# A streaming encoder layer on eight cores: the tiles that only a core's own frames need move out of the projection and into the slots of the delta rule

**Profile.** How to read it: one execution, slowest core, us unless ns; L and a number is a source line. 1 busy time by engine, 2 the same in 40 slices (tenths; PEclk the granted TensorE clock), 3 DMA queues, 4 the chain that set the end, 5 groups by cost and what they waited for, 6 DMA issues and landing times. The chain is left out here.

```text
span 1163.4 us, 15691 instructions; the slowest of 8 cores (1144.0 to 1163.4 us)
## 1 busy us (share of the span) xinstructions
PE 1037.9 (89%) x6284; PEld 906.8 (78%) x6284; DVE 524.8 (45%) x996; ACT 315.2 (27%) x777; POOL 186.3 (16%) x117
## 2 busy tenths in 40 slices
PE   5989999999999999999955888888998759999896
PEld 4757888888888888888844877887888648886895
DVE  5874123444433333344214677777665672222112
ACT  5731021211111111111014355545542342222001
POOL 4630000000000000000013444444212250000000
PEclk9989999999999999999977889998999779999998
DMA  6338333343444333423465643522110741000682
GB/s 219 126 90 236 93 94 93 93 132 109 122 136 134 97 93 93 132 93 110 138 160 126 178 83 95 140 66 66 39 37 1 172 145 77 1 1 1 228 295 59
DMA packets 75367, 128.02 MB, mean 110 GB/s; under 512 B 17792, under 2 KB 50624, under 8 KB 72992
## 3 DMA queue, kind: packets, MB, share of 16 engines
q1 hardware_dynamic: 63680, 114.04, 35.0%
q10 hardware_dynamic: 11616, 12.99, 3.1%
HBM read 110.71 MB, written 15.20 MB: 108 GB/s over the span
## 5 line engine op out<-in xcount | busy, mean ns | idle before, releaser
L495 PE MATMUL proj_acc<-proj_hn_hi,proj_w_hi 128*128 128x512 f32 (+1 forms) x672 | 266.4, 396 | 20.2 <-DVE proj_w_lo L385 13.5
L495 PE MATMUL proj_acc<-proj_hn_lo,proj_w_hi 128*128 128x512 f32 (+1 forms) x672 | 264.2, 393 | 0.0
L495 PE MATMUL proj_acc<-proj_hn_hi,proj_w_lo 128*128 128x512 f32 (+1 forms) x672 | 263.9, 393 | 0.0
L385 DVE TENSOR_TENSOR proj_w_lo<-proj_w_raw,proj_w_hi 128x512 fp32r<-128x512 f32 (+1 forms) x84 | 71.0, 853 | 245.1 <-ACT proj_w_hi L328 245.1
L495 PEld LDWEIGHTS proj_acc<-proj_hn_hi,proj_w_hi 128*128 128x128 f32 (+1 forms) x672 | 126.1, 188 | 50.5 <-issue 15.5
L495 PEld LDWEIGHTS proj_acc<-proj_hn_hi,proj_w_lo 128*128 128x128 f32 (+1 forms) x672 | 126.0, 188 | 28.6 <-issue 0.9
L495 PEld LDWEIGHTS proj_acc<-proj_hn_lo,proj_w_hi 128*128 128x128 f32 (+1 forms) x672 | 126.1, 188 | 27.5 <-issue 0.8
L328 ACT CAST proj_w_hi<-proj_w_raw 128x512 fp32r<-128x512 f32 (+1 forms) x84 | 50.5, 611 | 270.1 <-PE proj_acc L495 211.9
L539 PEld LDWEIGHTS proj_acc<-proj_hn_own,proj_w_raw 128*128 128x128 f32 x832 | 100.5, 195 | 4.5 <-issue 3.2
L539 PE MATMUL proj_acc<-proj_hn_own,proj_w_raw 128*128 128x133 f32 (+1 forms) x832 | 101.2, 283 | 3.0 <-DMA proj_w_raw<-in_w_tiles 3.0
L311 POOL COPY proj_tails<-proj_region 128x3 f32<-128x3 f32 x24 | 4.5, 186 | 491.4 <-DVE proj_region L418 491.4
(11 more groups left out here) (290 smaller groups left out, 1567.0 us busy)
## 6 DMA issues: line engine op xcount, KB each, us to landing
proj_w_raw<-in_w_tiles SPq DMA_DIRECT2D x96, 512.0 KB, 8.2
mixo_ring<-in_w_out_tiles SPq DMA_DIRECT2D x14, 1024.0 KB, 6.7
proj_region<-in_xT SPq DMA_DIRECT2D x16, 512.0 KB, 4.3
gdn_Lrep<-scratch_blocks SPq DMA_DIRECT2D x16, 512.0 KB
scratch_k<-proj_act_out ACTq DMA_DIRECT2D x8, 512.0 KB, 8.2
scratch_v<-proj_act_out ACTq DMA_DIRECT2D x8, 512.0 KB, 7.1
gdn_kv<-scratch_k SPq DMA_DIRECT2D x8, 512.0 KB, 6.3
gdn_kv<-scratch_v SPq DMA_DIRECT2D x8, 512.0 KB, 7.8
```

Source lines behind the costliest of these rows:

```text
L385: DVE.done(dve.tensor_tensor(w_lo[:, i % SPLIT, :, 0:n], raw_quarter(t, q)[:, :, 0:n], w_hi[:, i % SPLIT, :, 0:n].bitcast(F32), ALU.subtract),
L495: last = pe.matmul(acc_of(t, c)[0:n, :], w[:, i, k % QK, 0:n], h[:, k, cut(c)], start=(k == 0 and j == 0), stop=(k == KT - 1 and j == 2))
```

**Starting point.**

| what | value |
|---|---|
| median of 3 runs | 1163.3 us (1162.12 to 1165.14) |
| profiled execution, span of the slowest core | 1163.4 us (cores 1144.0 to 1163.4) |
| TensorE matmul busy | 1037.9 us, 89% |
| VectorE, ScalarE, GpSimd busy | 524.8, 315.2, 186.3 us |
| HBM read, written | 110.71 MB, 15.20 MB |
| TensorE clock granted, mean of the slowest core | 0.949 |

**Reference program.**

```python
hproj = rmsnorm(x, ln_in_w) @ w_in
qkv, z_g, b_g, a_g, cq, ckv, kr, z_m = jnp.split(hproj, points, axis=-1)
qkv, new_conv = causal_short_conv(qkv, conv_buf, w_conv)      # 4 taps, then silu
q, k, v = jnp.split(qkv, ...)                                 # q, k: l2norm
beta = sigmoid(b_g);  g = -exp(a_log) * softplus(a_g + dt_bias)
o_g, new_ssm = gated_delta_rule(q, k, v, g, beta, ssm0)       # a scan over blocks
o_g = rmsnorm(o_g, gdn_norm_w) * silu(z_g)
qm = rmsnorm(cq, q_norm_w) @ w_q_up;  c_kv = rmsnorm(ckv, kv_norm_w)
o_m = mla_attend(absorbed qm, rope, c_kv, k_rope) @ w_uv * silu(z_m)
y = x + concat([o_g, o_m]) @ w_out
```

**Modification.** Three edits. First, the projection keeps only the 21 whole tiles, with the other two ckv tiles last. The normalised own frames and the ring of raw weights outlive it, and one VectorE operation scales the own frames. Second, the 28 tiles become 448 steps of `fill`, one matrix product each, put at named places of the slots: 192 in slots -2 and -1, then 48 or 32 in each of slots 0 to 5. They accumulate in one PSUM bank of up to three tiles; ScalarE copies cq, z_g and z_m out of it, VectorE convolves q from it, and nothing goes through DRAM. Seven single banks are left to the delta rule's own phases. The latents and their up weights are loaded in slot 6, into the space of the raw weights and own frames. Third, GpSimd waits for VectorE's coefficients of chunk c+2 before it makes its masks.

```diff
...
 FRONT = 3
 ASIDE = 2
-BACK = 4
 def tile_order():
-    whole = [("bakr", 0)] + [("ckv", j) for j in range(C_TILES)] + [("k", j) for j in range(HEADS)] + [("v", j) for j in range(HEADS)]
-    own = [("cq", j) for j in range(C_TILES)] + [("q", j) for j in range(HEADS)] + [("zg", j) for j in range(HEADS)] + [("zm", j) for j in range(HEADS)]
-    order, taken = whole[:FRONT] + own[:ASIDE], ASIDE
-    for n, tile in enumerate(whole[FRONT:], 1):
-        order.append(tile)
-        upto = ASIDE + (len(own) - ASIDE - BACK) * n // (len(whole) - FRONT)
-        order += own[taken:upto]
-        taken = upto
-    return order + own[taken:]
+    ckv = [("ckv", j) for j in range(C_TILES)]
+    return [("bakr", 0)] + ckv[:FRONT - 1] + [("k", j) for j in range(HEADS)] + [("v", j) for j in range(HEADS)] + ckv[FRONT - 1:]
 ORDER = tile_order()
-WHOLE_KINDS = ("bakr", "ckv", "k", "v")
+N_WHOLE = len(ORDER)
+GROUPS = [("cq", 0, 3), ("cq", 3, 1)] + [(name, j, min(3, HEADS - j)) for name in ("q", "zg", "zm") for j in range(0, HEADS, 3)]
+FILL = [(name, first + i) for name, first, count in GROUPS for i in range(count)]
+GROUP_END = [sum(count for _, _, count in GROUPS[:g + 1]) for g in range(len(GROUPS))]
+OWN_Q = OWN + PRE
+RAW, HK = 6, KT // 2
...
+class Early:
+    def __init__(self, space):
+        self.hn_own = space.sb_right("hn_own", [P, KT, OWN_Q])
+        self.w_raw = space.sb_right("w_raw", [P, RAW, HK, P])
+        self.w_in = [space.sem(f"w_in{u}") for u in range(RAW)]
+def raw(t, u):
+    return (2 * t + u) % RAW
+def weights_loaded(eng, early, t, u):
+    eng.wait_ge(early.w_in[raw(t, u)], 16 * ((2 * t + u) // RAW + 1))
+def load_weights(eng, early, a, t, u, n=P):
+    src = a["w_bakr"] if t == 0 else a["w_tiles"][t - 1]
+    eng.dma_start(early.w_raw[:, raw(t, u), :, 0:n], src[:, HK * u:HK * u + HK]).then_inc(early.w_in[raw(t, u)], 16)
...
+        act_out = mix[:].rearrange("p f n -> p (f n)")[:, 0:2 * T].rearrange("p (u n) -> p u n", u=2)
...
+                if t == FRONT:
+                    ACTS.wait(dve, KT - 1, "own")
+                    DVE.done(dve.tensor_tensor(hn_own[:], hn_own[:], rstd_b[:, None, T - OWN_Q:].to_broadcast([P, KT, OWN_Q]), ALU.mult), 0, "own")
...
+BANKS = 7
+CONVS = sum(kind == "q" for kind, _, _ in GROUPS)
+ZG_LAST = max(g for g, (kind, _, _) in enumerate(GROUPS) if kind == "zg")
+FILL_STEPS = {(-2, "start"): 48, (-2, "y"): 16, (-2, "sum"): 48, (-1, "X"): 48, (-1, "P6"): 32}
+MOVED_AT = [(-2, "start"), (-2, "middle"), (-2, "middle"), (-1, "middle"), (-1, "end")]
+for n_slot, (_, _, n_tiles) in enumerate(GROUPS[len(MOVED_AT):]):
+    FILL_STEPS |= {(n_slot, "y"): 2 * n_tiles, (n_slot, "X"): 7 * n_tiles, (n_slot, "Y4"): 7 * n_tiles}
+    MOVED_AT.append((n_slot, "middle"))
+FILL_LAST = max(c for c, _ in FILL_STEPS)
+SILU_Q, SILU_ZG = 3, 3
...
-        q = s.sb("q", [P, OWN_CHUNKS, HEADS, P])
-        sqT = s.sb("sqT", [P, 2 * HEADS, P])
+        q = s.sb("q", [P, HEADS, OWN_CHUNKS * P])
+        SQ = 4
+        sqT = s.sb("sqT", [P, SQ, P])
...
-        B = [s.ps(f"b{i}", [P, 512]) for i in range(8)]
+        B = [s.ps(f"b{i}", [P, 512]) for i in range(BANKS)]
+        fill_ps = s.ps("fill", [P, 512])
...
+            def fill_weights(c, before_bounce):
+                for n in range(len(FILL) - RAW // 2):
+                    for u in range(2):
+                        if RELOADED[n, u] == (c, before_bounce):
+                            PE.wait(sp, n, f"w{u}")
+                            load_weights(sp, early, a, N_WHOLE + RAW // 2 + n, u)
...
+                if c == FILL_LAST + 1:
+                    projected(sp)
+                    PE.wait(sp, len(FILL) - 1, "w1")
+                    sp.dma_start(absorbed.ckv, d["ckv"].rearrange("k p n -> p k n")).then_inc(absorbed.ckv_in, 16)
+                    for h in range(HEADS):
+                        absorbed.up_weights(sp, a, h)
...
+                if live(c + 2):
+                    DVE.wait(pool, c + 2, "nle")
...
+            def move_groups(c, place_of):
+                for g in of_groups(c, place_of):
+                    kind, first, count = GROUPS[g]
+                    if kind == "q":
+                        continue
+                    filled(act, g)
+                    to = cq[:, first:first + count] if kind == "cq" else mix[:, HEADS * (kind == "zm") + first:HEADS * (kind == "zm") + first + count]
+                    if kind == "zg" and first == 0:
+                        projected(act)
+                    ACTS.done(act.copy(to, group_bank(g)), ORDINAL[g], kind)
             def slot(c, live):
+                move_groups(c, "start")
+                if c == SILU_Q:
+                    DVE.wait(act, CONVS - 1, "c3")
+                    own_q = q[:, :, own_columns(FIRST_OWN)[0]:]
+                    ACTS.done(act.activation(own_q, own_q, ACT.Silu), 0, "q_silu")
+                if c == SILU_ZG:
+                    ACTS.wait(act, ORDINAL[ZG_LAST], "zg")
+                    ACTS.done(act.activation(mix[:, 0:HEADS], mix[:, 0:HEADS], ACT.Silu), 0, "zg_silu")
...
+            def convolve(c, place_of):
+                for g in of_groups(c, place_of):
+                    kind, first, count = GROUPS[g]
+                    if kind != "q":
+                        continue
+                    n, x = ORDINAL[g], group_bank(g)
+                    heads = range(count)
+                    tap = lambda h, k: par[:, R_CONV + CONV_W * (first + h) + k:R_CONV + CONV_W * (first + h) + k + 1]
+                    y = q[:, first:first + count, own_columns(FIRST_OWN)[0]:]
+                    filled(dve, g)
+                    dve.wait_ge(cstate_in, 16)
+                    sample = x[:, :, STATE_AT - T + OWN_Q:STATE_AT - T + OWN_Q + PRE]
+                    DVE.done(dve.tensor_tensor(sample, sample, cstate[:, first:first + count], ALU.add), n, "state")
+                    own(n, "state")
+                    DVE.done(dve.tensor_copy(tails[:, first:first + count], x[:, :, OWN:OWN + PRE]), n, "tails")
+                    for h in heads:
+                        last = dve.tensor_scalar(y[:, h], x[:, h, 0:OWN], tap(h, 0), None, ALU.mult)
+                    DVE.done(last, n, "c0")
+                    for k in range(1, CONV_W):
+                        own(n, f"c{k - 1}")
+                        for h in heads:
+                            last = dve.scalar_tensor_tensor(y[:, h], x[:, h, k:k + OWN], tap(h, k), y[:, h], ALU.mult, ALU.add)
+                        DVE.done(last, n, f"c{k}")
...
+            def fill(c, hook):
+                for _ in range(FILL_STEPS.get((c, hook), 0)):
+                    n, k = divmod(steps[0], KT)
+                    steps[0] += 1
+                    t = N_WHOLE + n
+                    g = sum(end <= n for end in GROUP_END)
+                    first = GROUP_END[g - 1] if g else 0
+                    w = fill_width(GROUPS[g][0])
+                    if k == 0 and n == first and g:
+                        group_moved(pe, g - 1)
+                    if k % HK == 0:
+                        weights_loaded(pe, early, t, k // HK)
+                    last = pe.matmul(group_bank(g)[:, n - first], early.w_raw[:, raw(t, k // HK), k % HK], early.hn_own[:, k, OWN_Q - w:],
+                                     start=(k == 0), stop=(k == KT - 1))
+                    if k % HK == HK - 1:
+                        PE.done(last, n, f"w{k // HK}")
...
                 if c == 0:
                     dve(CHUNKS - 1, "S")
+                fill(c, "start")
                 if now:
                     for g in G2:
...
+                if now and has_q(c):
+                    for g in G2:
+                        heads("qS", c, queries(c), S, g)
+                fill(c, "y")
                 if now:
-                    if has_q(c):
-                        for g in G2:
-                            heads("qS", c, queries(c), S, g)
...
                         turn("oT", c - 1, o[:, (c - 1) % 2], g)
+                fill(c, "sum")
                 if c == -2:
                     query_sum()
                 for name, at_slot in QUERY_SLOT.items():
...
                 for name, at_slot in QUERY_SLOT.items():
                     if name in pairs and at_slot == c:
                         query_pair(pairs.index(name))
+                fill(c, "X")
                 if mid:
                     act(m, "Yx")
                     for g in G2:
@@ -1269,6 +1382,7 @@
...
                         heads("P4_", m, C4, Ym, g)
+                    fill(c, "Y4")
                     for g in G2:
                         heads("Y4_", m, X, pc, g, [(ACTS, m, "X1"), (ACTS, m, f"P4_{g}")])
...
                             heads("qI", m, queries(m), S_in, g)
+                    fill(c, "P6")
                     dve(m, "Y5_1")
                     corner("P6", m, Lm[:, :, 0:64], Ym[:, :, 64:])
...
+        flat = early.w_raw[:].rearrange("p r k n -> p (r k n)")
+        dead = early.hn_own[:].rearrange("p k n -> p (k n)")
```

(117 more changed lines are left out.)

249 lines of the change are left out of this document (106 added, 143 removed).

**After the run.** Run time went up by 0.64%.

The changed kernel takes 1.0064 times the time before (95% interval 1.0038 to 1.009): slower by 0.6%, where 1110 us was forecast. The profiled execution of it spans 1175.2 us on its slowest core, which is core 5, the same as before. TensorE's matmul time hardly moved (from 1037.9 to 1043.2 us), VectorE's busy time fell from 524.8 to 491.2 us, and 108.81 MB were read from HBM after 110.71.

What follows compares the result with a forecast made beforehand. TensorE was taken to bound the projection: 109 us leave it and return in the delta rule, 52 us of them hidden; 1163.3 - 109 + 57 = 1111 us, predicted as 1110 us, range 1084 to 1138 us.

Steps and rivals of the forecast that it cites:

- a better clock: In the delta rule, a fuller TensorE gets a better clock: at most some 19 us, counted as 14 us.
- What leaves the projection: In the projection, bound by TensorE, 448 products (896 pieces) leave and shorten the phase one for one, by 109 us.
- What comes back as work: In the delta rule the same 109 us return: 47 us in slots -2 and -1, 62 us in slots 0 to 5.
- The step that failed: TensorE's idle time gets filled: 18 of 26.5 us behind the projection, 20 of 28 us from 660 to 840 us.
- the 26.5 idle us: TensorE's idle time in the 60 us after the projection, including 7.8 us waiting for keys; about 18 us to be filled.
- the unlikely case: Slots chain through VectorE; inserted products delay it, weights queue behind keys: nothing hidden, 10 us waits, 1173 us; slower's chance 0.05.
- a small cost of its own: In the slots, VectorE's convolution and ScalarE's copies of the results take part of the gain; no separate size given.

**Why the prediction was wrong.**

The prediction was 1110 us, with 1084 to 1138 us as its range; the kernel became 0.6% slower, some 1171 us on the scale of the 1163.3 us before. It forecast that 109 us leave the projection, that 109 us of products come back in the delta rule, and that 52 us of them are hidden in TensorE's gaps and by a better clock.

- What leaves the projection: 109 us forecast, 102.2 us measured on the slowest core and 96.0 to 102.4 us over the eight. TensorE does bound the phase, but 64 of the pieces (7.4 us) had stood where TensorE otherwise waits for the low part of the next weights; the changed kernel shows that wait, 6.6 us. The rest of the difference was not traced.
- What comes back as work: right in size. The products of own frames, 896 recorded pieces, take 113.2 us in the delta rule on the slowest core.
- The step that failed is that 18 us and 20 us of TensorE's idle time in the delta rule would be filled. Of these 38 us nothing was won on the slowest core: its idle time there went from 62.6 to 68.5 us (on the other cores it changed by between -15.5 and +8.7 us). The old waits were filled (for the state 15.5 us to none, for Y 7.9 to 2.4 us), but new waits of 57.3 us took their place: 39.4 us for the weights of the inserted products and 17.9 us for VectorE, which itself waited for a 12 KB transfer. That is the main cause of the measured outcome. With the reloads of weights left out and the 12 KB transfer asked for first the kernel took 0.9587 of the time before, where the changed one took 1.0064; each of the two alone gave 0.9733 and 0.9915, and they add up.
- Part of the room was made by the DMA queue. Of the 26.5 idle us that the prediction found in the 60 us behind the projection, 14.3 ended 0.1 us after a load of weights had landed, which stands in no line that the prediction read. The products came into this stretch with requests for 12 MB of weights of their own.
- Why the weights are late: the prediction saw the danger that weights wait "behind the keys in the same DMA queue", gave it 10 us, and put it only into the unlikely case. It was sized at a quarter of what it measured. The 1173 us of that unlikely case lie close to the result, but by luck: it had nothing filled and 10 us of waits, where the old waits were in fact filled and 57.3 us of new ones came. SyncE's program had it wait until small blocks had been sent to DRAM, to be read back for VectorE, before it asked for weights whose buffers had been free for some 15 us. With the same bytes and only the order of the requests changed (the 12 KB first, and the weights ahead of that wait) the kernel took 0.9756 of the time before, about 1135 us, which is just inside the range.
- Not foreseen at all: the convolution of q on VectorE was taken for a small cost of its own, and its duration is indeed some 4 us a group. But it needs a 12 KB input at the tail of some 3 MB of requests, for which VectorE waited 23.7 us; the query norm stands behind it in VectorE's program, and TensorE waited 17.9 us for that. Asking for the 12 KB first took 1.5% off.
- A fuller TensorE was to get a better clock, worth 14 us, and did on four of the eight cores. On core 5 it rose from 0.77 to 0.86 in the first two slots of the delta rule and from 0.94 to 0.95 in the others, and TensorE's busy time there grew by 96.1 us for 109 us of work, so 13 us less; on cores 4 to 7 it grew by 96 to 101 us. On cores 0 to 3 the clock fell to 0.73 to 0.75 in the first two slots, and the busy time grew by 120 to 122 us, 11 to 13 us more than the 109 us. No run isolates why; without the stalls (no weights reloaded, the 12 KB first) these slots have 0.96 to 1.00 on all cores.
- Behind the delta rule the forecast had no term. In the profiled execution the stage took 269.5 and 272.3 us on cores 4 and 5, at a mean clock of 0.87, and 257.6 to 263.4 us on the others, at 0.91 to 0.92; before it was 255.7 to 261.0 us on all. In the profiled executions of all five variants measured later two or four cores had 0.86 to 0.88 there too. No run isolates it.
- GpSimd's wait for VectorE's coefficients, the third edit, had no term in the sum, and it helps. With this wait taken out again from the kernel with the mended order of requests, the time rose from 0.9756 to 0.9865 of the time before, by 13 us, to some 1148 us, outside the range. So the forecast was too bright even apart from the late transfers: of the 28 us that the mended kernel gains over the kernel before, 13 are this edit's and not the moved products'.

The 13 us go with one behaviour of the chip, as the traces show it: a VectorE operation of 8 elements a partition on two inputs in SBUF takes 0.17 us alone and 2.3 us beside a GpSimd mask that takes 2.36 us. The Trainium skill, "SBUF — State Buffer", section "Who interferes with whom", says that the port pair the two engines share is an exclusive lock, and that a VectorE instruction with two SBUF inputs contends with a GpSimd instruction that reads SBUF. The trace agrees: VectorE's operation ends within 0.03 us of GpSimd's, twice in a row.

On the queue, the Trainium skill, "DMA: Bandwidth & Descriptors", section "Issuing engines are not separate DMA queues", says that requests from several engines share the same 16 DMA engines and that spreading them only saves issue time. In this case the larger part of the loss lay ahead of the issue: some 15 us in which SyncE's program waited for something else before it asked. No run here puts the requests on another engine.

The last 0.017, between the kernel with all bytes in the mended order (0.9756) and the one that reloads no weights (0.9587), is two thirds in the first two slots of the delta rule, where two waits for loads are left (9.4 and 5.3 us), and one third in the slots after them, where VectorE waits 18.3 us instead of 4.3 us for the small blocks to come back from DRAM. What stays open is whether the order of requests or the rate of transfer delays them, and why the clock differs between cores.

**What to carry to other kernels.**

When work is moved into the gaps of another phase, move its inputs on paper too: for each, find when its buffer is free, what stands before its request in the issuing engine's program, and what that waits for. A gap that the compute engines leave can be a stretch in which the DMA queue is fullest (0.96 busy here, from 540 to 560 us), and the smallest transfer on the list can be the one that everything waits for. Look as well for very short VectorE operations with long durations beside GpSimd's; to hold GpSimd back for a moment can be worth more than its early start. And compare the granted clock of all cores, not of one.

**What the runs showed of the hardware that was not expected.**

- VectorE operations of 8 elements a partition took 2.3 us (median) beside GpSimd's masks and 0.168 us with GpSimd held back, at the same place of two programs that differ in that wait alone.
- A request on SyncE took 0.4 us to issue as a rule, but single requests of 512 KB took 4.6 and 6.4 us with megabytes outstanding (at 536.61 and 543.39 us in the changed kernel), and what SyncE had to do next came that much later.
- The gains of leaving out the reloads and of asking for the 12 KB first added up to within their intervals (0.033 and 0.015 apart, 0.048 together), although both act on one chain of slots: the stalls did not overlap in time.
- Within one program and one execution the first two slots of the delta rule ran at a clock of 0.73 to 0.75 on cores 0 to 3 and of 0.84 to 0.86 on cores 4 to 7.
